# Issuing half of the first input tensor from ScalarE's DMA queue at the start of a fused RWKV / GLA / FFN block on eight cores

**Profile.** One profiled execution on the slowest core, in us unless ns is written; L12 is line 12 of the kernel. 1 busy time (PEld: TensorE's weight loads), 2 busy tenths in 40 slices (PEclk: granted clock), 3 DMA queues, 4 the chain that ended last, 5 costly groups with the idle time before them and its releaser, 6 DMA issues. The chain is left out here.

```text
span 999.0 us, 26134 instructions; the slowest of 8 cores (984.4 to 999.0 us)
## 1 busy us (share of the span) xinstructions
PE 860.5 (86%) x11360; PEld 816.9 (82%) x11360; DVE 543.1 (54%) x1152; ACT 316.1 (32%) x758; POOL 190.7 (19%) x219
## 2 busy tenths in 40 slices
PE   3886967589999976599999997499999879899997
PEld 3786966479999953489888896499999879899997
DVE  4758676747999859346777675422210355222201
ACT  6326774641222336323333323140001220311111
POOL 3100001001122323644656610010000010100000
PEclk9987989889999978567999999799999899999999
DMA  9434310234544400100000002999879869789850
GB/s 259 147 95 138 109 61 1 73 119 164 217 152 161 171 24 0 38 4 3 5 4 5 4 5 75 322 325 298 284 236 302 274 203 292 254 253 297 278 185 22
DMA packets 43093, 146.29 MB, mean 146 GB/s; under 512 B 4770, under 2 KB 7586, under 8 KB 42980
## 3 DMA queue, kind: packets, MB, share of 16 engines
q1 hardware_dynamic: 42980, 144.63, 44.0%
HBM read 144.08 MB, written 0.52 MB: 145 GB/s over the span
## 5 line engine op out<-in xcount | busy, mean ns | idle before, releaser
L2495 PE MATMUL be_ps<-be_x,be_raw 128*128 128x130 f32 (+2 forms) x1792 | 206.1, 277 | 7.2 <-ACT be_x L2581 7.0
L2495 PEld LDWEIGHTS be_ps<-be_x,be_raw 128*128 128x128 f32 x1792 | 204.8, 193 | 8.3 <-issue 6.6
L243 PE MATMUL gp_acc<-xn_hi,wg_high 128*128 128x390 f32 (+1 forms) x216 | 56.1, 346 | 36.1 <-DVE gp_work L256 18.0
L2668 DVE RECIPROCAL be_root<-be_root 128x130 f32<-128x130 f32 (+1 forms) x8 | 7.7, 962 | 133.3 <-ACT be_root L2556 133.3
L2495 PE MATMUL be_ps<-be_inner,be_raw 128*128 128x130 f32 (+1 forms) x704 | 79.0, 275 | 0.0
L2495 PEld LDWEIGHTS be_ps<-be_inner,be_raw 128*128 128x128 f32 x704 | 78.9, 191 | 0.0
L243 PEld LDWEIGHTS gp_acc<-xn_hi,wg_high 128*128 128x128 f32 x216 | 41.0, 212 | 40.5 <-DVE gp_work L256 18.9
L1221 POOL TENSOR_TENSOR mixer<-rp_edge 128x256 f32<-128x256 f32 (+1 forms) x22 | 29.1, 1338 | 176.2 <-DVE rp_edge L256 176.2
L243 PE MATMUL rp_acc<-xn_hi,wr_high 128*128 128x390 f32 (+1 forms) x256 | 61.7, 333 | 0.6 <-DVE rp_edge L256 0.6
L243 PE MATMUL rp_acc<-xn_lo,wr_high 128*128 128x390 f32 (+1 forms) x256 | 60.6, 329 | 0.0
L243 PE MATMUL rp_acc<-xn_hi,wr_low 128*128 128x390 f32 (+1 forms) x256 | 59.9, 326 | 0.0
(11 more groups left out here) (334 smaller groups left out, 1679.2 us busy)
## 6 DMA issues: line engine op xcount, KB each, us to landing
be_raw<-in_ffn_gate SPq DMA_DIRECT2D x44, 512.0 KB, 5.1
be_raw<-in_ffn_up SPq DMA_DIRECT2D x44, 512.0 KB, 5.3
ada<-in_ada SPq DMA_DIRECT2D x34, 512.0 KB, 5.5
be_raw<-in_ffn_down SPq DMA_DIRECT2D x32, 512.0 KB, 4.9
be_raw<-in_conv_in SPq DMA_DIRECT2D x24, 512.0 KB, 5.1
rows<-in_ada SPq DMA_DIRECT2D x14, 512.0 KB, 7.0
wr_raw<-in_w_rwkv SPq DMA_DIRECT2D x14, 512.0 KB, 6.1
wg_raw<-in_w_gla SPq DMA_DIRECT2D x13, 512.0 KB, 6.7
```

What stands on the lines that cost most here:

```text
L243: mm = pe.matmul(acc[:, s % 2, b, 0:(last - first) * HB], part[:, s % 2, k], x[:, k, first * HB:last * HB], start=(k == 0 and part is self ...
L2495: mm = pe.matmul(bank(n, columns), raw[:, piece % R, at * P:(at + 1) * P], x_of(k), start=(k == 0), stop=(k == len(tiles) - 1))
L2668: dve.reciprocal(root[:, r % 2, cols(r)], root[:, r % 2, cols(r)]).then_inc(recip, 1)
```

**Old kernel.**

- time, median of 3 runs: 1004.65 us (1004.62 to 1005.04)
- the profiled execution's own time: 1000.75 us
- its span on the slowest core (core 0): 999.0 us
- spans of the eight cores: 984.4 to 999.0 us
- PE busy on core 0: 860.5 us, 86% of the span
- DVE, ACT, POOL busy: 543.1, 316.1, 190.7 us
- moved by the one hardware DMA queue: 144.63 MB

**Task.**

```python
xn = rms_norm(h, norm_mix_pre[i])        # h is x at first
z = xn @ w_in[i]
z_rwkv, z_gla = z[..., :RWKV_IN_WIDTH], z[..., RWKV_IN_WIDTH:]
...
# rms_norm: y = x * rsqrt(mean(x * x, axis=-1) + eps) * w
```

**Modification.** SP issues `vec`, the even chunks (0, 2, 4, 6), the weights and all that follows. The odd chunks (1, 3, 5, 7) are issued by ACT on its own DMA queue, all four ahead of its first wait. Semaphores, destinations, sizes and all computation stay as they are.

```diff
@@ @block.sync
             sp.dma_start(core.vec[:, :], dram["vec"]).then_inc(vec_loaded, 16)
             for k in range(KD):
-                sp.dma_start(h[:, k], dram["x"][:, k]).then_inc(stream_loaded[k], 16)
+                if k % 2 == 0:
+                    sp.dma_start(h[:, k], dram["x"][:, k]).then_inc(stream_loaded[k], 16)
                 if k == 0:
                     w.load(sp, 0)
                 elif k == 2:
@@ @block.scalar
+            for k in range(1, KD, 2):
+                act.dma_start(h[:, k], dram["x"][:, k]).then_inc(stream_loaded[k], 16)
             act.wait_ge(vec_loaded, 16)
             act.activation(c[:, :], core.vec[:, VEC["c"]:VEC["c"] + KD], ACT.Silu).then_inc(c_made, 1)
             for k in range(KD):
                 act.wait_ge(stream_loaded[k], 16)
```

**Estimate beforehand.** It took the turns of POOL and DVE, begun once square(1) ends, to bound the kernel. Removed issues 0, added issues 0 and order of arrival +3.4 on 1004.65 made 1008.1 us, range 1005.0 to 1010.5.

**Effect.** New time over old: 1.0043, so close to no change.

The changed kernel is slower: 1009.11 us median (1006.1 to 1009.66) against 1004.63 us of before on the same chips; the ratio is 1.0043, with a 95% interval of 1.0025 to 1.0061. A second set beside other kernels gave 1.0023 (0.9996 to 1.0049), which alone does not exclude 1. The profiled execution took 1009.66 us.

The account below looks back on a forecast made before the run.

Parts of the forecast that it names:

- What bounds the kernel: Early stages: POOL and DVE take turns from POOL's first addition, which waits for square(1); a shift there reaches the end.
- Removed and added issues at 0: Start: four issues leaving SP are worth 0; ACT's four, 1.7 to 2.6 us, hide in its 4.25 us idle.
- The order of arrival, +3.4: First transfers: chunks 3 and 5 go ahead of chunk 2, so square(1) ends 3.4 us later.
- order of issue: Sharing of two queues: bytes arrive by start of issue; +3.4 us, counted with halves as one case, 60%.
- halves: Rival on sharing: both queues get equal bytes; +3.8 us, 1008.4, counted with order of issue as one case, 60%.
- upper bound of sharing: First transfers: all four of ACT's chunks go ahead of chunk 2; written as 1040 KiB, 3.4 us more, 1011.5.
- The rest after tile 2, one for one: Products, drains and loads behind the first drain wait for each other, so the whole shift is kept to the end.
- Two queues that fill the slow start: Rival, first 6 us: two queues together move 316 GB/s from 2 us on; +0.9 us, 1005.6; chance 20%.
- The lower clock level: Rival, first half of PE's tile 1 runs at the lower clock: +3.2 us on top, 1011.3; chance 8%.
- SP's queue first: Rival, first transfers: chunk 1 arrives behind all SP has in flight and ACT stands; +7.7 us, 1012.3; chance 4%.
- no change: Rival: ACT's queue starts late, so the order of arrival stays; 1004.6; chance 8%, with all small gains.
- signs of being wrong: Faster first 6 us (more than 110 GB/s), a queue served unevenly, or a stage behind 54 us swallowing the shift.

Follow-up runs that it names:

- e4: Kernel before, one queue, with POOL's additions of squares made on DVE instead; ratio to before 0.9972 (0.9952 to 0.9992).
- e9: Second run of the changed kernel with POOL's additions of squares made on DVE, beside e8; median 1003.13 us, ratio to before 0.9997.
- e8: e4 again, on the same chip as e9: one queue, additions of squares on DVE; median 1002.40 us, ratio to before 0.9991.
- e6: The changed kernel once more, unaltered, as a control beside other kernels; ratio to before 1.0023 (0.9996 to 1.0049).
- e1: Kernel before, all transfers from SP's one queue, in the order in which two queues would start them; ratio to before 1.0021 (1.0006 to 1.0037).

**Why the prediction was right, and where its size was off.**

*What bounds the kernel.* Right, and more exactly than it was put: tile 2 follows POOL's first addition by 38.1 us in both kernels and in five of the six other runs that have additions on POOL. e4 shows the turns themselves.

*Removed and added issues at 0.* Right. SP's queue was shorter and nothing came of it; ACT's four issues took 2.15 us (0.73 to 2.88) and c was over at 5.1, near the 4.9 of the sum, behind idle time.

*The order of arrival, +3.4.* The mechanism was right, this term was too small: square(1) ended 5.08 us later on core 0, where 3.4 (order of issue) or 3.8 (halves) stood. Chunk 0 was met on core 0 (9.96 against 10.0), but not on the mean of the cores (10.5, 3.5 later than before and not 1.9). Weights 0 came at 14.34 against 13.4, chunk 2 at 18.49 against 16.85. The step that was mis-sized is the choice that two queues share bytes by order of issue or by halves, with its premise that the queues hold rows of the same size. The counts are those of turns by packet, and the 864-byte packets of `vec` gave ACT's queue 0.34 MB of lead by 4 us, which SP's never made up: 0.32 MB at 14 us, 1.1 us at 300 GB/s. On top of the 3.8 of halves that is 4.9, near the 5.08.

The same by the prediction's own sum, as an estimate: `vec`, chunk 0, weights 0 and chunk 2 are 512 rows on SP's queue, and ACT's four chunks are 512 rows too, so by turns all four are ahead of chunk 2. That is 3740 KiB or 3830 kB, complete at 16.7 and landed near 18.5, which is the prediction's upper bound of sharing. Weights 0 would complete 2765 kB and land near 15.4, chunk 0 near 12.0, and square(1) would be 5.3 late. Chunk 2 came so; the first two came sooner (14.9 and 10.5 as means), as the first 6 us moved more than before. Order of issue could not decide it. On core 0 the pairs of issues start within 0.02 us of each other (0.73 and 0.74, 1.17 and 1.19, 1.65 and 1.66, 2.12 and 2.14), and with the prediction's own 0.42 an issue ACT's would start at 0.73, 1.15, 1.57 and 1.99, each ahead of SP's, so its list has chunks 3, 5 and 7 one place too late. Against the 3220 KiB of that list the upper bound adds only chunk 7, 520 KiB or 1.7 us, and not the 1040 KiB and 3.4 us that the prediction wrote for its range.

The prediction had cited the rule of turns by packet from the Trainium skill (DMA: Bandwidth & Descriptors, "Queues, rings and completion order"), with which these counts agree, and then counted equal bytes; the size of a row of `vec` was in the program.

*The rest after tile 2, one for one.* Right in the main and not shown to be exact (slope 0.84 over the ten sets, e9 only 1.6 above e8 for 3.35 at tile 2). The measured +4.3 (0.43% of 1004.63) lies beside 5.0 at tile 2 with an interval of 2.5 to 6.1; e6 gave 2.3. That 1008.1 stands so near the measured 1009.11, with a term 1.7 too small, is in part luck: the time rose by less than tile 2.

*Rivals.* Two queues that fill the slow start: the mean of the first 6 us rose from 127 to 145 GB/s, but to 141 in e1 with one queue, so the second queue did little or nothing of it. The lower clock level came: on core 4 the granted clock was 0.50 (1.2 GHz) from 30 to 33 us, and 1.00 again from 36 us, ahead of tile 1. It cost nothing at tile 2, which follows POOL's first addition by 38.1 us there too. SP's queue first, and no change: neither was seen. Two of the prediction's signs of being wrong came in part: a faster first 6 us, and a queue that is served more bytes than the other.

**What to carry to other kernels.**

Here a second DMA queue added no bytes per second where the engines were busy (288 GB/s from 6 to 14 us with one queue and with two); it changed who was served first. Count what must have landed before the first chain can run on, and let nothing else start before it, on any queue. Where two queues ran together here, they moved equal numbers of packets, so a transfer of short rows at the head of one gave the other a lead in bytes (0.34 MB by 4 us).

**What the runs showed of the hardware.**

At the start of the program one core of each neighbouring pair (0 and 1, 2 and 3, and so on) gets its first transfers sooner. In the kernel before, xn_hi(0) starts at 8.14 and 5.78 on cores 0 and 1, 7.82 and 6.30 on 2 and 3, 7.71 and 5.50 on 4 and 5, 6.49 and 8.31 on 6 and 7. Core 1's row, to set beside core 0's in the earlier trace rows:

```profile
5.78 1.16 ACT L405 ACTIVATE xn_hi<-mixer,vec 128x1040 fp32r<-128x1040 f32 x1 [1.92 <-DMA mixer<-in_x]
```

In the first 6 us the four favoured cores moved 140 to 158 GB/s, the others 97 to 110; from 6 to 14 us all had 276 to 296. In the changed kernel the favoured ones were 0, 2, 5 and 7. Which core it is differs from execution to execution, and that is part of the spread of such early stages; its cause was not tested.
